# Row addition and modulation of a stage moved ahead of the fourteenth step's weights, with two load gates and the last conditioning pairs set one step later

## Chip, core and metric

The kernel runs on one core of one Trainium2 chip. The metric is the device time in microseconds (us) of one launch. Before the change three runs gave 1219.78, 1219.87 and 1222.44; the median is 1219.87.

## What is computed

One layer of a streaming encoder for 256 tokens of width 2048, in float32, modulated by one conditioning vector `c`. Cut to what matters here:

```python
c_act = silu(c)
mod = c_act @ w_ada + b_ada                     # 2048 x 12288
sh1, sc1, gt1, sh2, sc2, gt2 = split(mod, 6)
h = rms_norm(x, g_mix) * (1 + sc1) + sh1
proj = h @ w_in + b_in                          # rq, rk, rv, rg, aq, ak, av
ret = retention(rq, rk, rv, rg)
att = window_sink_attention(aq, ak, av, sinks)
x = x + gt1 * (concat(ret, att) @ w_out)
...                                             # feed-forward part and final norm
```

`h` needs columns of `sh1` and `sc1`, and so the product of `c_act` with the first 4096 columns of `w_ada`. The kernel computes these columns piece by piece while it already uses the pieces that are done.

## The kernel before, in words

**Steps.** The products with `w_in` run as numbered steps of 128x1024 weights. For each step SyncE (SP) loads the weights to `raw` (L368, 0.5 MB, eight slots), ScalarE (ACT) writes the rounded part `whi` (`hi`, L658), VectorE (DVE) the rest `wlo` (`lo`, L1014), and TensorE (PE) runs 24 matmuls of 256 columns: three passes (L1550, L1551, L1552) over eight column tiles. `whi` and `wlo` have four slots each. Steps are of three kinds in the part of interest: attention queries (`att_queries`, `load_queries`: steps 0, 2, 6, 8, 12, 15, ...), heads of the retention (`two_heads`, `load_heads`: steps 1, 3, 4, 5, 7, 9, 10, 11, 13, 14, ...), and later keys and values.

**Stages.** The 16 row tiles of `h` are made in five stages (`STAGE_K`: tiles 0-1, 2-3, 4-7, 8-11, 12-15). Stage 0 and 1 have one heads step for each of four groups, the later ones two. A heads step leaves its sums in PSUM, and `add_heads(stage, group)` on DVE (L1124) adds them to a copy in SBUF; the PSUM bank is needed again two head rows later, so `two_heads` waits on the semaphore `spill` that `add_heads` raises.

**Conditioning jobs.** GpSimd (POOL) loads `w_ada` in units of 0.5 MB (L532; unit (job, k), k = 0 to 15) into six or eight slots. Job 0 gives the columns for stages 0 and 1, job 1 those for stage 2, job 2 for stage 3, job 3 for stage 4. PE multiplies two units at a time with `c_act` (`first_pair`, L1662, for job 0; `ada_pair(job, n)`, L1679, n = 0 to 7), between steps. POOL loads the units of a later pair when PE has done an earlier one. When the eight pairs of a job are done, DVE adds the bias row (`pe_rows`, L1046; `first_rows`, L1039), PE sums rows into columns (`sum_columns`, L1623; `first_sums`, L1650), DVE writes scale and shift (`mod_cols`, L1064, L1066), and for each row tile of the next stage ACT modulates (`stage_in`, L676 and L679) and DVE makes the low part (`h_lo`, L1075). Units of later jobs that DVE multiplies itself (L1024) come in between (`lo_units`, `dve_unit`).

**What sets the order.** Every engine runs its own list in the order in which it is written, and waits on semaphores. SP's list has gates: `after_unit(job, k)` waits until that unit has landed, and everything behind it on SP waits too. In the lists before the change, DVE has between steps 10 and 13 of stage 1: `lo(11)`, `lo(12)`, `add_heads(1, 1)`, `lo(13)`, `add_heads(1, 2)`, `pe_rows(1)`. ACT makes `hi(13)` ahead of `stage_in(2)`. PE runs pairs 6 and 7 of job 1 behind step 10, then `sum_columns(1)`, then step 11.

Of the kernel before, what the change touches and what calls it, by code (L numbers as in the profile page):

```python
# [86 lines left out]
def build(nc, x, c, w_ada, b_ada, g_mix, w_in, b_in, sinks, w_out, g_ffn, w_up, w_conv, b_conv,  # L87
          w_down, w_final_ada, b_final_ada, g_final, rot, decay, masks, eye, out):
    ctx = ExitStack()
    with ctx:  # L90
# [167 lines left out]
        def raw_of(step):  # L258

            return raw[:, raw_slot(step), step % 2 * GW:(step % 2 + 1) * GW]  # L260
# [17 lines left out]
        def ada_slot(job, k):  # L278

            if job < 2:  # L280
                return k % (2 * RING)
            if job < JOB_SH2:
                return 2 + (KT * (job - 2) + k) % FRONT_SLOTS
            if job == JOB_SH2:
                return PE_SLOTS[k % 2]
            n = rows_before(job) + k
            return n % 2 if n < DVE_FIRST else n % RING

        def ada_of_slot(slot):
            return ada_raw[:, slot, :] if slot < RING else ada_more[slot - RING]  # L290

        def ada_value(job, k):

            if job < 2:
                return 16 * (2 * job + k // 8 + 1)
            if job < JOB_SH2:
                return 16 * (4 + (KT * (job - 2) + k) // FRONT_SLOTS + 1)
            if job == JOB_SH2:
                return 16 * ((4 + 2 * KT // FRONT_SLOTS) * (1 - k % 2) + k // 2 + 1)
            n = rows_before(job) + k  # L300
            if n < DVE_FIRST:
                return 16 * (4 + n // 2 + 1)
            before = 4 + DVE_FIRST // 2 if n % RING < 2 else 4 + 2 * KT // FRONT_SLOTS + 1
            return 16 * (before + (n - DVE_FIRST) // RING + 1)
# [34 lines left out]
        def _(sp):  # L339
# [24 lines left out]
            def load_step(step, src, k):  # L364

                if step >= 2 * RING:
                    sp.wait_ge(lo_ready, step - 2 * RING + 1)
                sp.dma_start(raw_of(step).rearrange("p (k n) -> p k n", k=k), src)\  # L368
                    .then_inc(front_in[step % (2 * RING)], 16)

            def load_queries(k):

                load_step(AQ_STEPS[k], w_in_k[:, k:k + 1, COL_AQ:COL_AQ + GW], 1)

            def load_heads(stage, group):

                col = (COL_RQ, COL_RK)[group // 2] + group % 2 * (GW // 2)
                for n, step in enumerate(SPILL_STEPS[stage][group]):
                    k = STAGE_K[stage][2 * n]
                    load_step(step, w_in_k[:, k:k + 2, col:col + GW // 2], 2)  # L380
# [5 lines left out]
            def after_unit(job, k):  # L386

                sp.wait_ge(ada_in[ada_slot(job, k)], ada_value(job, k))
# [7 lines left out]
            sp.wait_ge(xt_ps, 8)  # L396
            load_heads(0, 2)
            load_heads(0, 3)
            after_unit(0, 11)
            load_queries(2)  # L400
            load_heads(1, 0)
            after_unit(0, 15)
            load_queries(3)
            load_heads(1, 1)
            after_unit(1, 3)
# [3 lines left out]
            for stage in (2, 3):  # L409
                for group in range(4):  # L410
                    load_queries(STAGE_K[stage][group])
                    if stage == 2 and group == 0:
                        after_unit(1, 15)
                    load_heads(stage, group)
            load_keys_values(0)
            load_keys_values(1)
# [232 lines left out]
        def _(act):  # L649
            def hi(step):  # L650

                if step < STEP_RV:
                    act.wait_ge(front_in[step % (2 * RING)], 16 * (step // (2 * RING) + 1))
                else:
                    act.wait_ge(raw_in[raw_slot(step)], raw_value(step))
                if step >= RING:
                    act.wait_ge(step_done, step - RING + 1)
                nc.scalar.activation(whi[:, step % RING, :], raw_of(step), ACT.Copy).then_inc(hi_ready, 1)  # L658
# [9 lines left out]
            def hi_group(step0, start=0, stop=KT):  # L668
                for step in range(step0 + start, step0 + stop):
                    hi(step)  # L670
# [52 lines left out]
            def stage_in(stage):  # L723

                act.wait_ge(mod_ready, stage + 1)
                for k in STAGE_K[stage]:
                    modulate(k, 0, xT[:, k, :], 0, 0)
# [8 lines left out]
            hi_group(0, 5, 7)  # L736
            first_heads(1, 0)
            stage_in(1)
            hi_group(0, 7, 14)
            stage_in(2)  # L740
            hi_group(0, 14, 26)
            stage_in(3)
            hi_group(0, 26, 38)
            stage_in(4)
# [258 lines left out]
        def _(dve):  # L1003
# [8 lines left out]
            def lo(step):  # L1012
                dve.wait_ge(hi_ready, step + 1)
                nc.vector.tensor_tensor(wlo[:, step % RING, :], raw_of(step), whi[:, step % RING, :],  # L1014
                                        ALU.subtract).then_inc(lo_ready, 1)
# [57 lines left out]
            def h_lo(k, base):  # L1073
                dve.wait_ge(hhi_ready, base + k + 1)
                return nc.vector.tensor_tensor(hlo[:, k, :], mod_tmp[:, k % 2, :], hhi[:, k, :],  # L1075
                                               ALU.subtract).then_inc(hlo_ready, 1)
# [36 lines left out]
            def add_heads(stage, group):  # L1113

                which, h0 = group // 2, group % 2 * 2
                dve.wait_ge(step_done, SPILL_STEPS[stage][group][-1] + 1)
                if stage == 1:
                    dve.wait_ge(*((spill_act, spill_dve)[group % 2], 4 * which + 4))
                for h in (h0, h0 + 1):
                    n = 8 * (stage - 1) + 4 * which + h  # L1120
                    if stage > 1:
                        dve.wait_ge(spill, n - 8 + 1)
                    part = qk_part[which][:, h, :]
                    nc.vector.tensor_tensor(part if stage < 4 else qk_flat[which][:, h, :],  # L1124
                                            ps[:, SPILL_BANK[stage][4 * which + h], :], part, ALU.add).then_inc(spill, 1)
# [25 lines left out]
            lo(10)  # L1151
            add_heads(1, 0)
            lo(11)
            lo(12)
            add_heads(1, 1)
            lo(13)
            add_heads(1, 2)
            pe_rows(1)
            mod_cols(1, ADA_BANK[1], 0)
            for k in STAGE_K[2]:  # L1160
                h_lo(k, 0)
            add_heads(1, 3)
            for stage in (2, 3):
                first = AQ_STEPS[STAGE_K[stage][0]]
# [382 lines left out]
        def _(pe):  # L1547
# [120 lines left out]
            def ada_pair(job, n):  # L1668

                if n == 0:  # L1670
                    pe.wait_ge(mod_ready, 5 if job == JOB_SH2 else job)
                bank = ADA_BANK[job]
                for j in range(2):
                    k = 2 * n + j
                    slot = ada_slot(job, k)
                    pe.wait_ge(ada_in[slot], ada_value(job, k))
                    for b in range(2):
                        row = 32 * (2 * j + b)
                        last = nc.tensor.matmul(ps[row:row + 32, bank, :], c_pad[:, k, :],  # L1679
                                                ada_of_slot(slot)[:, b * 512:(b + 1) * 512],  # L1680
                                                start=n == 0, stop=True, skip_group_check=True)
                last.then_inc(ada_pe, 1)
# [71 lines left out]
            def att_queries(k):  # L1754

                pe.wait_ge(hlo_ready, k + 1)
                pe.wait_ge(lo_ready, AQ_STEPS[k] + 1)
                columns(AQ_STEPS[k] % RING, k, k == 0, lambda b: ps[:, AQ_BANK[b], :])
# [32 lines left out]
            for stage in (2, 3):  # L1791
                for group in range(4):
                    att_queries(STAGE_K[stage][group])
                    if group < 3:
                        ada_pair(stage, 3 * group)
                    else:
                        sum_columns(stage, ADA_BANK[stage], 0)
                    for i in range(2):
                        two_heads(stage, group, i)
                        if group < 2 or group + i == 2:  # L1800
                            ada_pair(stage, 3 * group + 1 + i)
            keys_values(0)
            keys_values(1)
            for k in STAGE_K[4]:
# [251 lines left out]
```

## Time and profile before

| | |
|---|---|
| time of the three runs | 1222.44, 1219.87, 1219.78 us |
| profiled execution: own time / span | 1221.27 / 1219.6 us |
| busy share of the span | PE 97%, DVE 74%, ACT 54%, POOL 15% |
| mean DMA rate | 281 GB/s |
| granted TensorE clock over the span | 0.988 |

How to read it: a share is an average over stages with different limits, so it says only that there is little idle time on PE to be had. In the profile's timeline each row has the start, the duration, the engine and line, the operation, and in brackets how long the engine had been idle and what ended that. In the table of windows the last three columns are the granted TensorE clock (1.00 is 2.4 GHz, 0.50 is 1.2 GHz), the busy share of the 16 DMA engines and the rate in GB/s.

### The profile page before, as it was taken

The page shows a single profiled execution, that of the slowest core. Times are in us where ns is not written, and L with a number is a line of the kernel's source. Part 1 is how long each engine was busy: PE and PEld are TensorE (multiplying, and loading weights), DVE is VectorE, ACT ScalarE, POOL GpSimd, SP SyncE. Part 2 cuts the span into 40 slices and gives each one's busy share as a digit, 9 for nine tenths or more (in the row PEclk, how much of TensorE's full clock was granted, in tenths as well). Part 3 has the DMA queues.
Part 4 walks back from the last instruction along what each step waited for, and adds up shares of the span by engine and source line. Part 5 has one row for each costly group of instructions (what it writes and reads, how often), then busy time and mean ns, then how long its engine had stood idle before and what let it go on. Part 6 is the DMA issues. An engine that isn't in the chain of part 4 may idle for free.

```text
span 1219.6 us, 19628 instructions
## 1 busy us (share of the span) xinstructions
PE 1177.9 (97%) x6800; PEld 986.6 (81%) x6800; DVE 899.0 (74%) x1111; ACT 656.4 (54%) x947; POOL 180.6 (15%) x307
## 2 busy tenths in 40 slices
PE   5979999999999999999999999999999999999995
PEld 3767879877888788888888888888888877888784
DVE  2435658798779787888787887887656666897886
ACT  5423325462746448566666565565655555545652
POOL 6333313121211110101011010100000000120101
PEclk9989999999999999999999999999999999999998
DMA  9999999999688894888878788886555457897841
GB/s 306 377 367 393 344 338 350 369 388 381 241 296 314 330 348 141 283 285 277 289 267 296 272 285 278 288 278 198 180 193 186 179 201 276 282 355 258 308 176 69
DMA packets 167478, 342.73 MB, mean 281 GB/s; under 512 B 10266, under 2 KB 103552, under 8 KB 166784
## 3 DMA queue, kind: packets, MB, share of 16 engines
q1 hardware_dynamic: 129072, 206.13, 48.9%
q0 software_dynamic: 37536, 134.30, 29.5%
q10 hardware_dynamic: 816, 1.58, 0.4%
q8 instruction: 34, 0.56, 0.2%
q14 instruction: 20, 0.16, 0.0%
HBM read 339.87 MB, written 2.10 MB: 280 GB/s over the span
## 4 chain that ended last, share of the span: by engine, by line
PE 87%; DMA 7%; DVE 2%; issue 1%; POOL 1%; ACT 1%; DVEq 0%; ACTq 0%; POOLq 0%
PE ps L1574 27%; PE ps L1550 14%; PE ps L1579 14%; PE ps L1552 14%; PE ps L1551 14%; DMA arena<-in_w_ada 4%; PE ps L1679 2%; DMA ada_raw<-in_w_ada 2%; DMA raw<-in_w_in 1%; DVE xb L1348 1%; POOL ada_raw L542 1%; DVE arena L1346 0%; PE ps L1856 0%; PE ps L1955 0%; PE ps L1641 0%
## 5 line engine op out<-in xcount | busy, mean ns | idle before, releaser
L665 ACT ACTIVATE whi<-raw 128x1024 fp32r<-128x1024 f32 x256 | 271.6, 1062 | 286.4 <-PE ps L1579 180.6
L1019 DVE TENSOR_TENSOR wlo<-raw,whi 128x1024 fp32r<-128x1024 f32 x256 | 312.0, 1223 | 103.9 <-ACT whi L665 103.9
L1574 PE MATMUL ps<-hh,whi 128*128 128x512 f32 x1408 | 353.0, 392 | 0.0
L1574 PEld LDWEIGHTS ps<-hh,whi 128*128 128x128 f32 x1408 | 253.2, 189 | 45.7 <-issue 0.4
L1550 PE MATMUL ps<-whi,hh 128*128 128x512 f32 x608 | 242.5, 399 | 1.3 <-DVE arena L1124 1.1
L658 ACT ACTIVATE whi<-raw 128x1024 fp32r<-128x1024 f32 x124 | 130.6, 1058 | 203.3 <-PE ps L1552 169.5
L1552 PE MATMUL ps<-whi,hh 128*128 128x512 f32 x608 | 237.6, 391 | 0.0
L1551 PE MATMUL ps<-wlo,hh 128*128 128x512 f32 x608 | 237.3, 390 | 0.0
L1024 DVE SCALAR_TENSOR_TENSOR acc<-ada_raw,c_act,acc 128x1024 f32<-128x1024 f32 (+1 forms) x176 | 225.2, 1279 | 10.8 <-DMA ada_raw<-in_w_ada 10.1
L1014 DVE TENSOR_TENSOR wlo<-raw,whi 128x1024 fp32r<-128x1024 f32 x124 | 151.0, 1220 | 73.4 <-ACT whi L658 73.4
L1579 PEld LDWEIGHTS ps<-hh,wlo 128*128 128x128 f32 x1408 | 192.1, 190 | 13.7
L1579 PE MATMUL ps<-hh,wlo 128*128 128x256 f32 x1408 | 196.3, 282 | 0.0
L1550 PEld LDWEIGHTS ps<-whi,hh 128*128 128x128 f32 x608 | 114.5, 188 | 32.4 <-issue 5.3
L1552 PEld LDWEIGHTS ps<-whi,hh 128*128 128x128 f32 x608 | 114.4, 188 | 24.5
L1551 PEld LDWEIGHTS ps<-wlo,hh 128*128 128x128 f32 x608 | 114.6, 189 | 23.5 <-issue 0.7
L532 POOL DMA_DIRECT2D ada_raw<-in_w_ada x132 | 74.0, 561 | 395.8 <-DVE acc L1024 359.8
L1550 PE MATMUL ps<-hh,whi 128*128 128x256 f32 x416 | 123.4, 297 | 3.1 <-DVE hh L1075 2.3
L1551 PE MATMUL ps<-hh,whi 128*128 128x256 f32 x416 | 119.5, 287 | 0.0
L1552 PE MATMUL ps<-hh,wlo 128*128 128x256 f32 x416 | 119.3, 287 | 0.0
L1550 PEld LDWEIGHTS ps<-hh,whi 128*128 128x128 f32 x416 | 82.5, 198 | 25.7 <-issue 25.7
L1552 PEld LDWEIGHTS ps<-hh,wlo 128*128 128x128 f32 x416 | 82.6, 199 | 0.0
L1551 PEld LDWEIGHTS ps<-hh,whi 128*128 128x128 f32 x416 | 82.6, 198 | 0.0
(161 smaller groups left out, 821.3 us busy)
## 6 DMA issues: line engine op xcount, KB each, us to landing
raw<-in_w_up SPq DMA_DIRECT2D x176, 512.0 KB, 4.4
ada_raw<-in_w_ada POOLq DMA_DIRECT2D x140, 512.0 KB, 6.9
raw<-in_w_down SPq DMA_DIRECT2D x44, 1024.0 KB, 6.3
ada_raw<-in_w_final_ada POOLq DMA_DIRECT2D x64, 512.0 KB, 5.1
arena<-in_w_ada POOLq DMA_DIRECT2D x52, 512.0 KB, 9.2
raw<-in_w_in SPq DMA_DIRECT2D x52, 512.0 KB, 9.0
raw<-in_w_in SPq DMA_DIRECT2D x16, 1024.0 KB, 8.8
raw<-in_w_out SPq DMA_DIRECT2D x16, 1024.0 KB, 7.4
```

The costliest lines, as they stand in the source:

```text
L532: pool.dma_start(dst, src).then_inc(ada_in[slot], 16)
L658: nc.scalar.activation(whi[:, step % RING, :], raw_of(step), ACT.Copy).then_inc(hi_ready, 1)
L665: nc.scalar.activation(whi[:, i % RING, :], raw_of(step0 + i), ACT.Copy).then_inc(hi_ready, 1)
L1014: nc.vector.tensor_tensor(wlo[:, step % RING, :], raw_of(step), whi[:, step % RING, :], ALU.subtract).then_inc(lo_ready, 1)
L1019: nc.vector.tensor_tensor(wlo[:, i % RING, :], raw_of(step0 + i), whi[:, i % RING, :], ALU.subtract).then_inc(lo_ready, 1)
L1024: nc.vector.scalar_tensor_tensor(a, w, c_col, a, ALU.mult, ALU.add).then_inc(ada_acc, 1)
L1550: nc.tensor.matmul(out_ap, lhs[0], rhs[0], start=start, stop=False, skip_group_check=skip)
L1551: nc.tensor.matmul(out_ap, lhs[0], rhs[1], start=False, stop=False, skip_group_check=skip)
L1552: return nc.tensor.matmul(out_ap, lhs[1], rhs[0], start=False, stop=True, skip_group_check=skip)
L1574: nc.tensor.matmul(bank_of(m), whi[:, slot, tile(m, j)], hh[:, k0 + j, :, :].rearrange("p i s -> p (i s)"), start=start and j == 0, stop=F ...
L1579: last = nc.tensor.matmul(bank_of(m)[:, 0:S], wlo[:, slot, tile(m, j)], hhi[:, k0 + j, :], start=False, stop=True, skip_group_check=True)
L1679: last = nc.tensor.matmul(ps[row:row + 32, bank, :], c_pad[:, k, :], ada_of_slot(slot)[:, b * 512:(b + 1) * 512], start=n == 0, stop=True, ...
```

## The change

It touches four lists. On SP, step 6 is gated on unit (0, 13) in place of (0, 11), step 7 is behind the gate on (0, 15) that stood between steps 7 and 8, and steps 13 and 14 are gated on unit (1, 13) in place of (1, 15). On DVE, `add_heads(1, 1)` goes ahead of `lo(12)`, and `lo(13)` behind `pe_rows(1)`, `mod_cols(1)` and the `h_lo` of stage 2. On ACT, `stage_in(2)` goes ahead of `hi(13)`. On PE, pairs 6 and 7 of jobs 2 and 3 go behind the two heads steps of group 2 in place of ahead of them and between.

```diff
             load_heads(0, 3)
-            after_unit(0, 11)
+            after_unit(0, 13)
             load_queries(2)
+            after_unit(0, 15)
             load_heads(1, 0)
-            after_unit(0, 15)
             load_queries(3)
...
                     if stage == 2 and group == 0:
-                        after_unit(1, 15)
+                        after_unit(1, 13)
                     load_heads(stage, group)
...
             stage_in(1)
-            hi_group(0, 7, 14)
+            hi_group(0, 7, 13)
             stage_in(2)
-            hi_group(0, 14, 26)
+            hi_group(0, 13, 26)
...
             lo(11)
+            add_heads(1, 1)
             lo(12)
-            add_heads(1, 1)
-            lo(13)
             add_heads(1, 2)
             pe_rows(1)
             mod_cols(1, ADA_BANK[1], 0)
             for k in STAGE_K[2]:
                 h_lo(k, 0)
+            lo(13)
             add_heads(1, 3)
...
                     att_queries(STAGE_K[stage][group])
-                    if group < 3:
+                    if group < 2:
                         ada_pair(stage, 3 * group)
-                    else:
+                    elif group == 3:
                         sum_columns(stage, ADA_BANK[stage], 0)
                     for i in range(2):
                         two_heads(stage, group, i)
-                        if group < 2 or group + i == 2:
-                            ada_pair(stage, 3 * group + 1 + i)
+                        if group < 3:
+                            ada_pair(stage, 3 * group + i + (group < 2))
```

DVE before, from `lo(11)` and `lo(12)` (the first row) to `add_heads(1, 3)` (the last):

```order
L1014 TENSOR_TENSOR wlo<-raw,whi 128x1024 [waits hi_ready] x2
L1124 TENSOR_TENSOR xb<-ps,xb 128x512 [waits spill_dve,step_done]
L1124 TENSOR_TENSOR xb<-ps,xb 128x512
L1014 TENSOR_TENSOR wlo<-raw,whi 128x1024 [waits hi_ready]
L1124 TENSOR_TENSOR gate<-ps,gate 128x512 [waits spill_act,step_done]
L1124 TENSOR_TENSOR gate<-ps,gate 128x512
L1046 TENSOR_TENSOR acc<-ps,acc 128x512 [waits ada_pe,bias_in]
L1064 COPY mod_col<-ps 128x4 [waits ada_red]
L1066 SCALAR_TENSOR_TENSOR mod_col<-ps,g_col 128x4 [waits dve_link]
L1075 TENSOR_TENSOR hh<-arena,hh 128x256 [waits hhi_ready] x4
L1124 TENSOR_TENSOR gate<-ps,gate 128x512 [waits spill_dve,step_done]
```

The same stretch of DVE in the changed kernel:

```order
L1014 TENSOR_TENSOR wlo<-raw,whi 128x1024 [waits hi_ready]
L1124 TENSOR_TENSOR xb<-ps,xb 128x512 [waits spill_dve,step_done]
L1124 TENSOR_TENSOR xb<-ps,xb 128x512
L1014 TENSOR_TENSOR wlo<-raw,whi 128x1024 [waits hi_ready]
L1124 TENSOR_TENSOR gate<-ps,gate 128x512 [waits spill_act,step_done]
L1124 TENSOR_TENSOR gate<-ps,gate 128x512
L1046 TENSOR_TENSOR acc<-ps,acc 128x512 [waits ada_pe,bias_in]
L1064 COPY mod_col<-ps 128x4 [waits ada_red]
L1066 SCALAR_TENSOR_TENSOR mod_col<-ps,g_col 128x4 [waits dve_link]
L1075 TENSOR_TENSOR hh<-arena,hh 128x256 [waits hhi_ready] x4
L1014 TENSOR_TENSOR wlo<-raw,whi 128x1024 [waits hi_ready]
L1124 TENSOR_TENSOR gate<-ps,gate 128x512 [waits spill_dve,step_done]
```

The split of step 13's weights (L1014) has moved from ahead of the row addition (L1046) to behind the four low parts (L1075), and now stands ahead of `add_heads(1, 3)`. The split of step 12 has moved behind `add_heads(1, 1)`, the first pair of L1124.

SP's loads from step 4 to step 16, as a difference; `ada_in3`, `ada_in5` and `ada_in7` are the gates on conditioning units, `lo_ready` the wait for a free slot of `raw`:

```order
 L368 DMA raw<-in_w_in 128x2x512 [waits xt_ps]
 L368 DMA raw<-in_w_in 128x2x512
-L368 DMA raw<-in_w_in 128x1024 [waits ada_in3]
-L368 DMA raw<-in_w_in 128x2x512
-L368 DMA raw<-in_w_in 128x1024 [waits lo_ready,ada_in7]
+L368 DMA raw<-in_w_in 128x1024 [waits ada_in5]
+L368 DMA raw<-in_w_in 128x2x512 [waits ada_in7]
+L368 DMA raw<-in_w_in 128x1024 [waits lo_ready]
```

Steps 6 and 7 now wait for later units, and step 8 follows step 7 without a gate of its own.

## Rows read from the trace of the kernel before

**Rows 1.** Page: the chain of work that ended last, shares by engine

```profile
PE 87%; DMA 7%; DVE 2%; issue 1%; POOL 1%; ACT 1%; DVEq 0%; ACTq 0%; POOLq 0%
```

**Rows 2.** Windows: busy time of each engine, granted clock, DMA share, GB/s

```profile
70.00:80.00 10.00, 8.19 (x67) 5.54 (x65) 3.10 (x4) 1.06 (x1) 2.97 (x5) 1.00 0.91 325
83.20:93.30 10.10, 7.50 (x35) 7.51 (x36) 4.84 (x11) 4.91 (x10) 1.46 (x2) 0.50 1.03 397
100.00:110.00 10.00, 10.00 (x80) 7.12 (x79) 4.17 (x5) 3.17 (x3) 3.22 (x5) 1.00 1.04 390
130.00:150.00 20.00, 20.00 (x165) 17.22 (x163) 12.72 (x18) 9.65 (x14) 4.86 (x7) 1.00 0.87 317
```

**Rows 3.** Timeline of PE, stage 1 and the entry to stage 2

```profile
41.31 0.64 PE L1662 MATMUL ps<-arena,c_pad 128*32 128x256 f32 x8 [0.17 <-DMA arena<-in_w_ada]
...
47.38 0.64 PE L1662 MATMUL ps<-arena,c_pad 128*32 128x256 f32 x8 [1.53 <-DMA arena<-in_w_ada]
...
50.94 0.95 PE L1650 MATMUL ps<-ones,acc 128*128 128x1 f32 x8
...
74.06 0.36 PE L1550 MATMUL ps<-hh,whi 128*128 128x256 f32 x1 [0.84 <-DVE xb L1124]
...
77.11 1.92 PE L1679 MATMUL ps<-arena,c_pad 128*32 128x512 f32 x16
85.80 1.87 PE L1623 MATMUL ps<-pick,acc 128*128 128x2 f32 x8 [6.76 <-DVE acc L1046]
87.52 0.56 PE L1550 MATMUL ps<-hh,whi 128*128 128x256 f32 x1
```

**Rows 4.** Timeline of DVE, step 13 and the row addition

```profile
82.72 1.23 DVE L1014 TENSOR_TENSOR wlo<-raw,whi 128x1024 fp32r<-128x1024 f32 x1 [8.21 <-ACT whi L658]
83.86 1.28 DVE L1124 TENSOR_TENSOR gate<-ps,gate 128x512 f32<-128x512 f32 x2
85.06 0.68 DVE L1046 TENSOR_TENSOR acc<-ps,acc 128x512 f32<-128x512 f32 x1
```

**Rows 5.** Timeline of ACT, step 13 and step 14

```profile
81.63 1.06 ACT L658 ACTIVATE whi<-raw 128x1024 fp32r<-128x1024 f32 x1 [9.58 <-DMA raw<-in_w_in]
...
91.87 1.04 ACT L658 ACTIVATE whi<-raw 128x1024 fp32r<-128x1024 f32 x1
```

**Rows 6.** Step 13's load on SP (L368), from its issue to its landing

```profile
DMA to landing us min/median/max: 5.3/5.3/5.3
```

**Rows 7.** Timeline of PE, stage 2 at the full clock

```profile
96.02 1.07 PE L1679 MATMUL ps<-ada_raw,c_pad 128*32 128x512 f32 x8
97.02 0.39 PE L1550 MATMUL ps<-hh,whi 128*128 128x256 f32 x1
...
100.10 1.07 PE L1679 MATMUL ps<-arena,c_pad 128*32 128x512 f32 x8
...
108.22 1.06 PE L1679 MATMUL ps<-ada_raw,c_pad 128*32 128x512 f32 x8
...
131.36 0.95 PE L1623 MATMUL ps<-pick,acc 128*128 128x2 f32 x8
132.17 0.37 PE L1550 MATMUL ps<-hh,whi 128*128 128x256 f32 x1
```

**Rows 8.** Units on POOL: those of pair (2, 3), then two ahead of them

```profile
L532 POOL DMA_DIRECT2D ada_raw<-in_w_ada x2: 721/729/737, 97.4 to 98.1; - x2
...
DMA to landing us min/median/max: 7.9/8.6/9.2
...
ada_raw<-in_w_ada POOLq DMA_DIRECT2D x2, 512.0 KB, 14.4
```

**Rows 9.** Timelines of PE and DVE at the end of stage 3

```profile
173.32 1.05 PE L1679 MATMUL ps<-ada_raw,c_pad 128*32 128x512 f32 x4 [0.76 <-DMA ada_raw<-in_w_ada]
...
174.97 1.28 DVE L1024 SCALAR_TENSOR_TENSOR acc<-ada_raw,c_act,acc 128x1024 f32<-128x1024 f32 x1 [0.98 <-DMA ada_raw<-in_w_ada]
...
180.17 0.95 PE L1623 MATMUL ps<-pick,acc 128*128 128x2 f32 x8
```

## The prediction

> **What bounds the kernel now.** I read the chain of waits first: PE carries 87% of it and DMA 7% [rows 1], so a gain has to come from PE idle time or from slow PE time. Next I went through the windows. Between 70 and 80 us PE is busy for 8.19 of 10 us and DMA moves only 325 GB/s; from 83.2 to 93.3 us the granted clock is 0.50, that is 1.2 GHz; from 100 to 110 us PE is full, at 2.4 GHz, and DMA runs at 390 GB/s with a busy share of 1.04, which I take as all it can give [rows 2]. So there is one hole, and behind it two streams that are both full.
>
> The timelines show how the hole comes about. PE ends the last pair of job 1 at 77.11 + 1.92 = 79.03 us and starts the row sums at 85.80, after 6.76 us idle that a DVE addition ended [rows 3]. That addition (L1046, 0.68 us) started at 85.06, right behind `add_heads(1, 2)` at 83.86 and `lo(13)` at 82.72 [rows 4]. `lo(13)` had waited for `hi(13)`, and `hi(13)` for the landing of step 13's weights at 81.63 [rows 5], 5.3 us after their issue [rows 6]. The issue was gated on unit (1, 15), which therefore landed at 81.63 - 5.3 = 76.3 us. Nothing in the row addition needs step 13. It is an order on DVE, and PE pays for it twice: it waits 6.76 us and then works at the half clock until about 93 us.
>
> **The change, part by part.** Everything is counted against the profiled execution, 1221.27 us with a span of 1219.6; the median of the runs is 1.40 us lower, and I take the same gain off it.
>
> *Row addition ahead of `lo(13)`.* Behind pair 7, DVE has only the addition left; `add_heads(1, 2)` needs step 10, which ends before pairs 6 and 7 begin, so its 1.28 us lie beside those 1.92 us. From the start of the addition to the start of the sums took 85.80 - 85.06 = 0.74 us. The wait falls from 6.76 to 0.74: **6.02 us**.
>
> *Clock.* Waits of 1.53 us and 0.84 us on PE [rows 3] left the clock at 2.4 GHz; the wait of 6.76 us was followed by the 0.50 of 83.2 to 93.3 us. With 0.74 us left I expect no fall. The sums took 87.52 - 85.80 = 1.72 us at the low clock and 132.17 - 131.36 = 0.81 at the high one. Steps 11 and 12 took 96.02 - 87.52 = 8.50 us, where one step at the high clock takes 100.10 - 97.02 = 3.08 us [rows 7], two 6.16. Together 0.91 + 2.34 = **3.25 us**.
>
> *`add_heads(1, 1)` ahead of `lo(12)`.* The wait of 0.84 us at 74.06 was for its first head row [rows 3]; step 12 needs `lo(12)` only three steps later. **0.84 us**.
>
> *`lo(13)` and `hi(13)` behind the modulation.* What is late next is step 13. From the start of step 11 to the end of the four modulations on ACT took 91.87 - 87.52 = 4.35 us; then `hi(13)` 1.06, `lo(13)` 1.23 and the first head row of `add_heads(1, 3)`, half of 1.28, make 7.28 us. PE needs steps 11 and 12 (6.16) and pair (2, 0) (97.02 - 96.02 = 1.00), 7.16 us. **Minus 0.1 us**; the bounds are 0 and, if the second head row is waited for as well, minus 0.8.
>
> *Gates of steps 6 and 7.* Unit (0, 15), for which PE waited 1.53 us at 47.38, has less beside it and lands earlier; that gain ends where unit (1, 15), at 76.3 us, becomes the wait: PE now wants it in the last quarter of the pairs' 1.92 us, at 78.55, and 0.84 us earlier in the changed kernel, so at most 1.4 us is to be had. Against it: step 6's load now waits for unit (0, 13), which landed at 41.31. A lone load takes 5.3 us, which gives 46.6; with `hi` 1.06, `lo` 1.23 and the row addition 0.68 behind it, `first_sums(1)` can start at 49.6, earlier than the 50.94 of now. With the 9.2 us of a unit under load [rows 8] it would be 53.5, 2.6 us late. So plus 1.4 to minus 2.6; I take **0**, as 5.3 is the duration of the same kind of load.
>
> *Gate of steps 13 and 14.* Their loads, and the six behind them on SP, go out up to two units earlier and fill part of the hole in the DMA rate. PE does not wait for them any more. They run beside the units of pairs (2, 1) and (2, 2), priced below. POOL's list keeps its order; units of pairs (3, 1) and (3, 2) are issued when pairs 6 and 7 of job 2 are done, a step later than now, but stand three pairs ahead of their use: nothing.
>
> *Pairs 6 and 7 a step later.* In stage 2 the addition of job 2 follows `add_heads(2, 2)` on DVE anyway, 1.28 us beside the pair's 1.00: nothing. In stage 3 it counts, next.
>
> So PE could stand 6.02 + 3.25 + 0.84 - 0.1 = **10.0 us** earlier at step 13. Whether it can keep that is a matter of supply. The last unit of job 3 landed just when PE went on at 173.32 us, after a wait of 0.76 us [rows 9]: there DMA, not PE, set the time. All that lies ahead of it has to be moved in any case, and the rate that was not used is 10 x (390 - 325)/390 = 1.7 us in 70 to 80 and 20 x (390 - 317)/390 = 3.7 us in 130 to 150 us [rows 2]. If all of it is filled, that unit lands 5.4 us earlier. Behind it now come half a pair and two steps, and the sums at 180.17, 6.85 us after 173.32. In the changed order one step less follows the pair, but DVE becomes the wait: the unit that it multiplies itself came 1.65 us after (174.97 - 173.32), then its row 1.28, head rows 1.28, addition 0.74, 4.95 us in all. The gain at the sums of stage 3 is 5.4 + 6.85 - 4.95 = **7.3 us**. That is less than 10.0, and the 2.7 us between them also cover what pairs (2, 3) to (2, 5) may wait for in stage 2: their units took up to 9.2 us, two ahead of them 14.4 [rows 8], and the second of pair (2, 3), wanted at half a pair after 108.22 and landed at 98.1 + 9.2 = 107.3, has 1.4 us to spare. Behind stage 3 nothing is changed. **Forecast: 7.3 us**, 1221.27 to 1213.97 in the profiled execution, 1212.6 against the median.
>
> **Rivals.**
>
> *The supply is fixed (0.16).* Only the hole that the change itself touches is filled, 1.7 us, because the units of 130 to 150 us are released by PE and their latency stays. Then 1.7 + 6.85 - 4.95 = 3.6 us, 1216.3. For it speaks the share of 1.04 in 100 to 110 us, against it that those units are released earlier as well. The Trainium skill, "DMA: Bandwidth & Descriptors", section "Issuing engines are not separate DMA queues", says that transfers started by different engines end up on the same 16 DMA engines and interleave. By that rule a gate on SP orders bytes and makes none, which speaks against the change. The trace agrees so far: the two queues together give 390 to 397 GB/s [rows 2].
>
> *The supply keeps up (0.17).* Pairs that come a step later never wait, PE keeps 10.0 us and loses the 0.76 us wait too: 10.8 us, 1209.1; with 1.4 us from the early gates 1207.7. For it: 2.9 us of room per pair. Against it: the full rate.
>
> *The clock falls all the same (0.07)*, at a stop that I do not see, and the 3.25 us are paid elsewhere: 7.3 - 3.25 = 4.05, 1215.8.
>
> *Slower: the units starve (0.04).* Eight loads of SP go out early beside the units. PE takes a pair every 100.10 - 96.02 = 4.08 us, so a unit has to land every 2.04 us; those of pair (2, 3) did, 2.0 us apart (97.4 + 7.9 and 98.1 + 9.2) [rows 8]. If units came 3.0 us apart, 13 pairs of jobs 2 and 3 would wait 1.92 us each, 25 us, and the kernel would be 25 - 10 = 15 us slower, 1234.9. It decides from 2.42 us on (10 us over 26 units). Against it: SP's eight loads also stood beside the units (2, 1) and (2, 2) before.
>
> *The change does not do what it says (0.04).* The addition waits for pair 7 late, because unit (1, 15) lands behind the early loads of steps 13 and 14; then the time is that of before, 1219.9. A lone load needs 5.3 us to land, and that unit is only two behind the gate, so it should be through.
>
> **How the numbers follow.** Forecast 0.52, rivals as above. A change of under 0.3%, 3.66 us, cannot be told from none here, so faster means below 1216.2. Faster: 0.52 + 0.17, half of the fixed supply and two thirds of the clock case, 0.81. Within 0.3%: the other halves and the case of no effect, 0.15. Slower: 0.04. The range runs from the case of kept supply with half of the early gates, 1208.3, to a little above that of fixed supply, 1217.0, which leaves out the slow case, the idle one and the tails.
>
> **What would show it.** Right: the row sums of job 1 start under 1.5 us after pair 7; no 0.50 between 80 and 95 us; step 13 starts 9 to 10.5 us earlier than at 97.02; the wait ahead of stage 3's sums is DVE's, 1 to 2 us, and they start near 173 us. Wrong: a DMA wait ahead of pair (2, 3) of over 2 us, a clock fall before 180 us, or a first wait at `first_sums(1)` of over 2 us. If PE loses nothing in stage 3, the supply term was too small.

## The result, and the profile after

Eleven runs of the changed kernel have a median of 1217.37 us (1214.61 to 1218.89), eleven of the kernel before, taken beside them, 1222.24. The ratio is 0.9962, with a 95% interval from 0.9949 to 0.9974: 0.38% or 4.6 us faster (0.0038 x 1222.24), with the interval 3.2 to 6.2 us. The forecast of 7.3 us is a ratio of 0.9940, outside the interval, and the median lies 0.4 us above the range. So the sign was right and the size was not: some 60% of the gain came. The range was laid from the median of three runs, 1219.87; the eleven have 2.4 us more, and 4.6 us off the lower one would be 1215.2, inside the range, so the 0.4 us are a matter of the base; the miss in the gain is not. The profiled execution took 1218.0 us, its span is 1216.3.

The windows of the changed kernel, at the columns of [rows 2] (busy time of PE, its weight loads, DVE, ACT and POOL, then the granted clock, the DMA share and GB/s):

```profile
40.00:50.00 10.00, 9.94 (x96) 8.47 (x96) 2.79 (x5) 1.35 (x3) 4.60 (x7) 1.00 1.03 375
52.84:59.67 6.83, 6.83 (x31) 5.15 (x32) 2.74 (x6) 3.82 (x6) 1.47 (x2) 0.50 1.03 389
70.00:80.00 10.00, 10.00 (x82) 7.97 (x79) 4.04 (x5) 1.38 (x2) 4.80 (x7) 1.00 0.94 334
83.20:93.30 10.10, 8.81 (x74) 7.78 (x72) 5.58 (x11) 7.54 (x12) 5.84 (x10) 1.00 1.04 390
100.00:110.00 10.00, 9.05 (x66) 6.30 (x60) 4.50 (x5) 2.00 (x3) 2.83 (x4) 1.00 1.03 390
130.00:150.00 20.00, 20.00 (x162) 17.09 (x163) 12.11 (x17) 9.63 (x14) 6.32 (x10) 1.00 0.94 343
```

The stretch from 83.2 to 93.3 us, at 0.50 before, is at 1.00. But there is a new row with 0.50, from 52.84 to 59.67 us, in stage 1. The clock did not cease to fall; it fell 30 us earlier. (A stretch at 0.50 near 30 us stands in every kernel; the last section has it. The mean over the span is 0.988 before and after.)

PE's timeline at the places of [rows 3], [rows 7] and [rows 9] (start, duration, instruction, idle time and what ended it):

```profile
52.84 1.44 PE L1650 MATMUL ps<-ones,acc 128*128 128x1 f32 x6 [2.44 <-DVE acc L1039]
84.10 0.83 PE L1623 MATMUL ps<-pick,acc 128*128 128x2 f32 x6 [0.88 <-DVE acc L1046]
92.42 0.37 PE L1550 MATMUL ps<-hh,whi 128*128 128x256 f32 x1 [0.41 <-DVE gate L1124]
105.59 1.05 PE L1679 MATMUL ps<-ada_raw,c_pad 128*32 128x512 f32 x4 [0.95 <-DMA ada_raw<-in_w_ada]
177.39 0.83 PE L1623 MATMUL ps<-pick,acc 128*128 128x2 f32 x6 [0.69 <-DVE acc L1046]
```

Read it from above. `first_sums(1)` waited 2.44 us; before, at 50.94, it had not waited at all [rows 3]. The row sums of job 1 waited 0.88 in place of 6.76 us. Step 13 began at 92.42 instead of 97.02, 4.6 us earlier, where the prediction wanted 9 to 10.5. The second unit of pair (2, 3) was waited for, and the sums of stage 3 came 2.78 us earlier (180.17 before [rows 9]). Behind stage 3 little changes, and the span is 3.3 us shorter. Two of the prediction's own signs of being wrong are there: a first wait at `first_sums(1)` of over 2 us, and a fall of the clock behind it.

The chain of waits says where the first row comes from (start, duration, what):

```profile
42.02 7.83 DMA raw<-in_w_in
49.87 1.07 ACT whi L658
51.00 1.11 issue
52.84 1.87 PE ps L1650 x8
...
93.07 12.48 DMA ada_raw<-in_w_ada
105.59 1.05 PE ps L1679 x4
```

The first four rows are the gate of step 6. Its load goes out at 42.02 us, behind unit (0, 13), and lands 7.83 us later; then `hi(6)`, then on DVE `lo(6)` (it runs in the piece of 1.11 us that the chain calls "issue"), and behind `lo(6)`, since DVE runs its list in order, the row addition that PE waits for:

```profile
50.96 1.23 DVE L1014 TENSOR_TENSOR wlo<-raw,whi 128x1024 fp32r<-128x1024 f32 x1 [1.91 <-ACT whi L658]
52.10 0.68 DVE L1039 TENSOR_TENSOR acc<-ps,acc 128x512 f32<-128x512 f32 x1
```

It is the pattern that the change took away at step 13 (a row addition behind the low part of a step whose weights are late), made anew at step 6. First theory, then: the missing time was lost in stage 1, by this gate. The rival: the DMA supply of stages 2 and 3 sets the end, and whatever PE gains at the entry is cut back there.

### The profile page after: what moved, and what is told of

Its sections match the earlier page's. It is cut to its first block, busy times and chain, and to the rows that moved or that the text cites. A ratio compares the mean times of both kernels' runs of the same rounds, so it can differ in the third digit from the quotient of the medians.

```text
span 1216.3 us, 19627 instructions
## 1 busy us (share of the span) xinstructions
PE 1179.5 (97%) x6800; PEld 986.4 (81%) x6800; DVE 898.9 (74%) x1111; ACT 656.0 (54%) x947; POOL 180.3 (15%) x307
## 4 chain that ended last, share of the span: by engine, by line
PE 86%; DMA 7%; DVE 3%; issue 1%; POOL 1%; ACT 1%; DVEq 0%; ACTq 0%; POOLq 0%
PE ps L1574 27%; PE ps L1579 14%; PE ps L1550 14%; PE ps L1552 13%; PE ps L1551 13%; DMA ada_raw<-in_w_ada 3%; DMA arena<-in_w_ada 3%; PE ps L1679 2%; DMA raw<-in_w_in 1%; DVE acc L1024 1%; DVE xb L1348 1%; POOL ada_raw L542 1%; DVE arena L1346 0%; PE ps L1856 0%; PE ps L1955 0%
## 5 line engine op out<-in xcount | busy, mean ns | idle before, releaser
L1014 DVE TENSOR_TENSOR wlo<-raw,whi 128x1024 fp32r<-128x1024 f32 x124 | 150.9, 1219 | 56.5 <-ACT whi L658 56.4
```

## Experiments

All ratios are to the kernel before, with 95% intervals. The times are those of each profiled execution, in us; between two executions they scatter by about 1 us (`first_sums(0)`, ahead of everything that the change touches, starts at 24.3 to 25.4).

| kernel | ratio | `first_sums(1)` | half clock, 50 to 60 us | step 13 | sums of stage 3 |
|---|---|---|---|---|---|
| before | 1 | 50.94 | none | 97.02 | 180.17 |
| changed | 0.9962 (0.9949 to 0.9974) | 52.84 | 6.83 us | 92.42 | 177.39 |
| old early gates | 0.9952 (0.9935 to 0.9970) | 50.65 | none | 87.17 | 173.28 |
| rows ahead of `lo(6)` | 0.9945 (0.9928 to 0.9963) | 49.80 | none | 87.26 | 173.19 |
| step 6's old gate alone | 0.9948 (0.9934 to 0.9962) | 50.79 | none | 87.30 | 173.50 |
| gates only | 0.9994 (0.9981 to 1.0007) | 52.90 | 6.83 us | 92.02 | 180.19 |
| order only | 0.9973 (0.9964 to 0.9982) | 50.04 | none | 86.56 | 175.81 |
| old pairs | 0.9980 (0.9968 to 0.9992) | 52.23 | 3.41 us | 90.26 | 178.18 |

### Old early gates

```diff
-            after_unit(0, 13)
+            after_unit(0, 11)
             load_queries(2)
-            after_unit(0, 15)
             load_heads(1, 0)
+            after_unit(0, 15)
```

> The changed kernel with the gates of steps 6 and 7 where they stood before. First theory (the loss is in stage 1: step 6 lands late, lo(6) holds up the row addition, first_sums(1) waits 2.4 us and PE then works at half clock): first_sums(1) starts at 50.9 us as before, no half clock between 50 and 60 us, step 13 starts near 92.4 - 5.1 = 87.3 us, and the end is 7 us ahead of the kernel before, a ratio of 0.994. Second theory (the DMA supply of stages 2 and 3 sets the end, whatever PE gains at the entry): step 13 also starts near 87.3 us, but the waits ahead of pairs (2, 3) to (2, 5) grow by about 5 us and the end stays 3 to 5 us ahead of the kernel before, a ratio of 0.996 to 0.9975.

`first_sums(1)` waited for nothing, the clock stayed at 2.4 GHz, and step 13 came at 87.17 us, 5.25 earlier than in the changed kernel, as the first theory has it. The sums of stage 3 came 4.1 us earlier than in the changed kernel, and the ratio of 0.9952 lies between the two forecasts, nearer to the rival's range. The intervals of this kernel and the changed one overlap, so it is the traces that carry the verdict, and two of the runs that follow (rows ahead, step 6's old gate) are two other ways to the same end: the three kernels without the wait of over 2 us lie at 0.9945 to 0.9952, the one with it at 0.9962.

### The row addition ahead of `lo(6)`

```diff
             lo(5)
-            lo(6)
             first_rows(1)
+            lo(6)
             mod_cols(0, FIRST_BANKS[1], 0, 1)
```

> The changed kernel, early gates kept, with the row addition first_rows(1) ahead of lo(6) on VectorE. First theory: the addition follows lo(5) at 49.1 us and ends at 49.8, PE ends step 4 at 50.3 and starts first_sums(1) without a wait; no half clock between 50 and 60 us; step 13 starts near 86.7 us (5.1 us as without the early gates, and 0.7 us that unit (0, 15) lands earlier); end 7 to 8 us ahead of the kernel before, a ratio of 0.9935 to 0.9945, and below the kernel with the old early gates by 0 to 0.7 us. If the late landing of step 6 itself were the trouble, PE would wait ahead of step 6 instead, by some 2 us near 56 us, and the clock would fall there. Second theory: the stop in stage 1 goes as well, but the end stays at a ratio of 0.996 to 0.9975.

The gates stay, one instruction on DVE moves. DVE of this kernel:

```profile
47.32 1.22 DVE L1014 TENSOR_TENSOR wlo<-raw,whi 128x1024 fp32r<-128x1024 f32 x1
48.45 0.68 DVE L1039 TENSOR_TENSOR acc<-ps,acc 128x512 f32<-128x512 f32 x1
51.01 1.23 DVE L1014 TENSOR_TENSOR wlo<-raw,whi 128x1024 fp32r<-128x1024 f32 x1 [1.87 <-ACT whi L658]
```

and PE:

```profile
49.80 0.95 PE L1650 MATMUL ps<-ones,acc 128*128 128x1 f32 x8
87.26 0.36 PE L1550 MATMUL ps<-hh,whi 128*128 128x256 f32 x1 [0.41 <-DVE gate L1124]
168.31 1.05 PE L1679 MATMUL ps<-ada_raw,c_pad 128*32 128x512 f32 x4 [1.19 <-DMA ada_raw<-in_w_ada]
173.19 1.05 PE L1623 MATMUL ps<-pick,acc 128*128 128x2 f32 x8 [0.76 <-DVE acc L1046]
```

`lo(6)` is as late as in the changed kernel (51.01 against 50.96), and that costs nothing now: the addition is done ahead of it, PE starts the sums at 49.80 without a wait. Step 6 itself is not waited for (55.90 us, with no idle time ahead of it). But PE is 0.85 us ahead of the kernel with the old early gates at the sums (49.80 against 50.65) and no longer ahead at step 13. A part of it goes ahead of step 7, which waits for head rows that stand on DVE behind the low part of step 8:

```profile
60.53 0.36 PE L1550 MATMUL ps<-hh,whi 128*128 128x256 f32 x1 [0.51 <-DVE gate L1108]
```

It is the same pattern, small, at a third place. The ratio of 0.9945 is 6.7 us, and 6.98 us at the sums of stage 3. Of the two streams between, the windows show what is left of the holes:

```profile
52.84:59.67 6.83, 6.83 (x58) 5.16 (x57) 3.38 (x5) 3.75 (x6) 2.11 (x3) 1.00 1.04 391
70.00:80.00 10.00, 9.14 (x74) 6.43 (x73) 5.72 (x7) 1.76 (x2) 4.14 (x6) 1.00 0.96 357
130.00:150.00 20.00, 20.00 (x161) 16.12 (x160) 11.28 (x12) 6.41 (x7) 6.78 (x10) 1.00 1.04 388
```

With PE early, the window of 130 to 150 us, at 317 GB/s before [rows 2] and 343 in the changed kernel, is at 388: the hole that the prediction filled is filled here.

### Step 6's old gate alone

```diff
-            after_unit(0, 13)
+            after_unit(0, 11)
             load_queries(2)
```

> The changed kernel with the gate of step 6 alone back at unit (0, 11); step 7 stays behind the gate on (0, 15). First theory (step 6's load, and not that of step 7, holds up the row addition): step 6 lands by 47 us, lo(6) ends by 49 us, first_sums(1) starts within 0.3 us of the end of step 4, near 50.5 us, no half clock between 50 and 60 us, step 13 near 87.2 us, ratio 0.9940 to 0.9952. If step 7's later load mattered too, PE would wait over 1 us ahead of step 7 near 60 us, step 13 would come at 88 us or later and the ratio would be 0.9955 or above.

The wait at `first_sums(1)` was 0.44 us, no half clock, step 13 at 87.30 us, ratio 0.9948. So it is step 6's gate; step 7 behind (0, 15) costs nothing that this run can tell (step 13 at 87.30 against 87.17 us).

### Gates only

```diff
-            after_unit(0, 11)
+            after_unit(0, 13)
             load_queries(2)
+            after_unit(0, 15)
             load_heads(1, 0)
-            after_unit(0, 15)
...
-                        after_unit(1, 15)
+                        after_unit(1, 13)
```

> The kernel before with the three gates alone, no change on VectorE, ScalarE or PE. First theory: first_sums(1) starts at 52.8 us behind a wait of 2.4 us, half clock from 53 to 60 us, PE 5 us later than before at pairs (1, 2) to (1, 7); step 13's weights now land two units earlier, so lo(13) is done about when pair 7 ends near 84 us, the old wait of 6.8 us falls below 2 us and the half clock of 83 to 93 us is gone as well: step 13 starts 3 to 4 us earlier than at 97.02, and the end is 1 to 3 us ahead, a ratio of 0.9975 to 0.999. If the order on VectorE and ScalarE were what took the old wait away, that wait would stay over 4 us and the ratio would be 1.002 to 1.004.

This is the kernel before with SP's list alone changed:

```profile
52.90 1.77 PE L1650 MATMUL ps<-ones,acc 128*128 128x1 f32 x8 [2.12 <-DVE acc L1039]
84.18 0.27 PE L1623 MATMUL ps<-pick,acc 128*128 128x2 f32 x1 [0.89 <-DVE acc L1046]
```

Both first-theory rows are there: the wait in stage 1 and the half clock behind it, and, with the old order on DVE, no wait of 6.76 us any more. PE is 5 us later and step 13's load two units earlier, so `lo(13)` (78.87 us) is done before pair 7 is. Step 13 starts at 92.02 us, no later than in the whole change: **with the early gates, the new order on DVE and ACT has nothing left to take away at the entry.** Gates and order are two ways to remove the same wait. But the ratio is 0.9994, a gain that cannot be told from none, and the sums of stage 3 are at 180.19. The 5.0 us were given back: PE waited 1.26 and 1.07 us for the units of pair (2, 3), and it lost smaller amounts at the pairs behind that. The expectation was 1 to 3 us; 0.7 was measured (0.0006 x 1221.41), and its interval reaches from 2.3 us faster to 0.9 slower.

### Order only

The other half: the diff's parts on DVE and ACT, with SP's gates and PE's pairs as before.

> The kernel before with the new order on VectorE and ScalarE alone: all gates and pairs as before. By the prediction's terms PE comes to step 13 6.02 + 3.25 + 0.84 - 0.1 = 10.0 us earlier (87.0 in place of 97.02 us); no early gate holds it back and nothing is gained by pairs a step later, which the run with the old pairs put at 2.0 us. First theory (terms of the entry right, supply cuts them): no half clock between 50 and 95 us, step 13 at 87 us, waits of 3 to 5 us in stages 2 and 3 together, row sums of stage 3 near 180.17 - 5 = 175.2 us, ratio 0.9955 to 0.9965, that is about what the whole change gives. If the order alone were worth the whole 7.3 us of the forecast, the row sums of stage 3 come at 173 us, ratio 0.9940.

This run prices the prediction's first four terms by themselves. Step 13 starts at 86.56 us, 10.46 us earlier, where the terms gave 10.0, and the clock is at 1.00 throughout 50 to 95 us. Of the 10.46 us, 0.90 are there at `first_sums(1)` already (50.04 against 50.94), up to which this kernel's lists are those of the kernel before: that is scatter, and behind it the order gave 9.56 us. The sums of stage 3 are 4.36 us earlier and the ratio is 0.9973, less than was expected (0.9955 to 0.9965): of 10.46 us at the entry, 6.1 were cut. The profiled execution (1214.89 us) was the shortest of its eleven; the median is 1218.0.

### Old pairs

The changed kernel with PE's last two pairs of jobs 2 and 3 where they stood before.

> The changed kernel with pairs 6 and 7 of jobs 2 and 3 in their old places. If the last unit of job 3 sets the time in stage 3 (it landed at 172.55 us), it lands there again, PE waits for it some 1 to 3 us, and the row sums of stage 3 start 6.85 us behind it, near 179.4 us in place of 177.39: 2 us slower than the changed kernel, a ratio to the kernel before of 0.998. If supply does not bind there, PE comes to the pair without a wait and the ratio stays at 0.9962.

The ratio is 0.9980 as expected (2.2 us slower than the changed kernel), but not for the reason given alone. The wait at `first_sums(1)` was 1.63 us here, the half clock 3.41 us, so step 13 came 2.16 us earlier than in the changed kernel, and yet the sums of stage 2 (129.06 us against 129.37) had only 0.3 us left of it. From step 13 to the sums of stage 2 the kernels with old pairs lose 4.4 to 4.8 us of what they had gained at step 13 (order only, gates only, old pairs), those with the new places 2.6 to 3.4 (changed, old early gates, rows ahead, step 6's old gate). So the pairs a step later are worth about 1.5 us in stage 2 already, where the prediction put them at nothing, and the rest in stage 3.

### Four orders for what is left

On top of the kernel with the row addition ahead of `lo(6)`: (a) VectorE's units 0 and 1 issued behind the units of pair (2, 3); (b) `after_unit(3, 15)` on SP ahead of step 38; (c) both; (d) `after_unit(1, 15)` back ahead of steps 13 and 14.

```diff
-            dve_unit(0)
-            dve_unit(1)
...
             for n in range(3, PAIRS):
                 pair_units(2, n)
+                if n == 3:
+                    dve_unit(0)
+                    dve_unit(1)
```

```diff
             load_keys_values(1)
+            after_unit(3, 15)
             for k in STAGE_K[4]:
                 load_queries(k)
```

> The kernel with the row addition ahead of lo(6) (span 1210.9 us, ratio 0.9945), and VectorE's units 0 and 1 issued behind the units of pair (2, 3) in place of ahead of them. Third theory (part of the gain was lost because loads that are not needed yet stand ahead of those that PE waits for): the units of pair (2, 3) land near 94.3 and 96.4 us in place of 98.5 and 100.6, the wait of 1.07 us ahead of the second goes, pairs (2, 4) to (2, 7) do not wait, and PE stays 1.1 us earlier up to stage 3. Rival (the rate is full, every order gives the same): the wait of about 1 us appears again ahead of pair (2, 4) or (2, 5), or VectorE's unit 0 comes late and holds up lo(20). In stage 3 both expect the last unit of job 3 near 168.3 us again, so the end gains nothing by it: ratio 0.9945.

> The kernel with the row addition ahead of lo(6), and the loads of steps 38 to 41, of which 38 to 40 (1.5 MB, 3.9 us at 390 GB/s) landed ahead of unit (3, 15), gated on that unit. Third theory: unit (3, 15) lands near 165 in place of 168.27 us, the wait of 1.19 us ahead of it goes, the row sums of stage 3 start near 172.0 in place of 173.19 us, and the steps, needed from 180 us on, land in time: 1.2 us less, ratio 0.9935. Rival: the wait goes, but steps 38 to 41 land late or the wait turns up in stage 4 (where 1.03 us stands at 212.9 us): ratio 0.9945 or above.

> The kernel with the row addition ahead of lo(6), with both new orders: VectorE's units 0 and 1 behind pair (2, 3), and steps 38 to 41 gated on unit (3, 15). Third theory: both waits go, 1.07 + 1.19 = 2.3 us less at the row sums of stage 3 (170.9 us), ratio 0.9927. Rival (the rate is full and sets the end in any order): at most one of the two waits goes for good, ratio 0.9935 to 0.9945.

> The kernel with the row addition ahead of lo(6), and steps 13 and 14 gated on unit (1, 15) again, as in the kernel before. The prediction's step (this gate gives nothing, PE does not wait for those loads any more): step 13's load is issued near 77 in place of 74.4 us, lands by 83 us, in time for hi(13) near 84 us; the units of pairs (2, 0) to (2, 3) land up to 2 us earlier, and the time is the same, ratio 0.9945, or up to 1 us less as the wait of 1.07 us ahead of pair (2, 3) shrinks. If the early gate is what fills the hole in the DMA rate, the loads behind it land 2 to 3 us later, PE waits for them between 95 and 110 us, and the row sums of stage 3 come 1 to 3 us later: ratio 0.9955 to 0.997.

| kernel | ratio | step 13 | sums of stage 3 |
|---|---|---|---|
| (a) | 0.9955 (0.9939 to 0.9972) | 86.54 | 173.32 |
| (b) | 0.9947 (0.9929 to 0.9964) | 86.71 | 170.86 |
| (c) | 0.9940 (0.9920 to 0.9961) | 86.93 | 172.54 |
| (d) | 0.9949 (0.9934 to 0.9965) | 87.59 | 173.99 |

In (a) pair (2, 3) has its units in time, and pair (2, 4) waits instead, longer. PE and the window behind:

```profile
103.47 1.05 PE L1680 MATMUL ps<-arena,c_pad 128*32 128x512 f32 x4 [1.61 <-DMA arena<-in_w_ada]
105.42 1.07 PE L1680 MATMUL ps<-arena,c_pad 128*32 128x512 f32 x2 [0.90 <-DMA arena<-in_w_ada]
```

```profile
105.00:109.00 4.00, 3.58 (x13) 1.92 (x14) 0.56 (x1) 0.00 (x0) 1.35 (x2) 0.57 1.04 388
```

That is the rival's answer: at full rate another order moves the wait to the next pair (the line numbers are one higher in this kernel), and here the clock fell behind it. In (b) the order helps: PE comes to the sums of stage 3 with no wait for the unit and none for DVE, 2.33 us earlier than without the gate, though its sums of stage 2 came 1.5 us later (125.93 against 124.44). The times do not show it; its profile has the half clock at 101.6 to 105.0 and again at 292.8 to 299.6 us, where the kernel with the row addition ahead of `lo(6)` has none, and a wait of 1.71 us in stage 4 in place of 1.03, as its rival had it. (c) has the lowest median of all, 1212.63 us, but its interval holds the ratios of all the others, and 0.9940 is what its rival said. (d) differs in time by nothing that can be measured; its sums of stage 3 are 0.8 us later. None of the four is told from 0.9945; what the traces show, one of each kernel, is that the last wait in stage 3 can be taken away by an order, and that in stage 2 this one order does not do it.

## Why the prediction missed, step by step

**Row addition, clock, `add_heads(1, 1)`, `lo(13)`: held.** The wait of 6.76 us became 0.88 (0.74 was said), the half clock of 83 to 93 us went, the wait of 0.84 us at 74.06 went, and step 13 waited 0.41 us for the second head row, within the bounds of 0 to 0.8. Order only has the sum: 9.56 us behind `first_sums(1)` for 10.0. That gates only takes the wait of 6.76 us away as well, without the new order, the prediction did not see.

**Gates of steps 6 and 7: this step failed.** The prediction took 0, between plus 1.4 and minus 2.6; it was minus 5.1 (step 13 at 92.42 against 87.3 in the three kernels that avoid the wait). Two errors made it. The first: the duration of 5.3 us was that of step 13's load [rows 6], in a stretch that moved 325 GB/s [rows 2], and not that of a lone load. Step 6 loads between 37 and 50 us, and the trace of before had both the rate there and the duration of that very load:

```profile
40.00:50.00 10.00, 8.11 (x78) 5.99 (x77) 5.03 (x8) 2.82 (x4) 3.06 (x5) 1.00 1.04 379
```

```profile
raw<-in_w_in SPq DMA_DIRECT2D x1, 512.0 KB, 8.9
```

(the first row is a window of before, the second its DMA issue of step 6 at 36.83 us, with the time to landing at the end). A gate moved from 36.8 to 42 us meets the same full rate; it took 7.83. So the end that the prediction called a bound, 9.2 us, was near the likely value. The second: that bound carried no clock. A wait of over 2 us on PE was priced at itself. The sums started 52.84 - 50.94 = 1.9 us later; by pair (1, 1) PE was 60.96 - 55.89 = 5.07 us behind the kernel before, so 3.17 us more went with 6.83 us at half clock. The prediction drew the line for the clock between 1.53 and 6.76 us for one place, and did not ask it of the other. And the trace of before had a wait in between, at the entry to stage 0, with the half clock behind it (PE's row, then the window):

```profile
27.63 0.36 PE L1550 MATMUL ps<-hh,whi 128*128 128x256 f32 x1 [2.26 <-DVE hh L1075]
```

```profile
28.50:32.00 3.50, 3.50 (x19) 3.50 (x17) 2.29 (x2) 1.36 (x2) 2.69 (x4) 0.51 1.03 376
```

A wait of 2.26 us was followed by a half clock there, so a bound of 2.6 us of waiting had to be priced with the clock.

**Gate of steps 13 and 14: nothing.** Held as far as (d) can tell: the ratio differs by 0.0004, well inside the intervals, the sums of stage 3 by 0.8 us.

**Pairs a step later.** Right in sum, wrong in place. Order only and the kernel with the old early gates differ by 2.5 us at the sums of stage 3 (the gate that they differ in besides is worth 0.8 us in (d)'s trace), 1.9 was said; but about 1.5 us of it arise in stage 2.

**Supply.** The forecast was the sum 5.4 + 6.85 - 4.95: the last unit of job 3 lands 5.4 us earlier, and the sums follow it after 4.95 us in place of 6.85. In the changed kernel PE went on with that unit at 172.59 us, 0.73 us earlier than at 173.32, and the sums came 4.80 us later: it is the 5.4 that did not come. The size was right for the case it was made for: in the kernel with the row addition ahead of `lo(6)` the two are 5.01 (168.31 us) and 4.88, and the three kernels that do come to step 13 near 10 us earlier (9.7 to 9.9) have 6.67, 6.89 and 6.98 us at the sums of stage 3, where 7.3 was said. The form was wrong. It was written as a ceiling that lets a smaller gain through, and by that the changed kernel should have kept its 4.6 us; it kept 2.78. What the runs show is nearer to a fee: pair (2, 3)'s second unit, released by PE, goes out 98.1 - 93.07 = 5.0 us earlier than before [rows 8] and takes 12.48 in place of 9.2 us; with PE another 5 us earlier (the chain of the kernel with the row addition ahead of `lo(6)`) it takes 12.71:

```profile
87.91 12.71 DMA ada_raw<-in_w_ada
100.67 1.05 PE ps L1679 x4
```

Some 3 us go in either case, 2.6 and 2.8 up to the sums of stage 2, and PE's rows show where: from pair (2, 3) to pair (2, 4) PE took 6.07 us in the changed kernel and 6.18 in the other, 4.08 before (108.22 to 112.30). 0.95 and 1.07 of that is the wait; another 1.0 goes because the halves of the broken pair take 1.05 us each, where an unbroken pair takes 1.06 in all; and pair (2, 4) loses 0.6 more (1.64 and 1.66 us long). In the kernel with the row addition ahead of `lo(6)`:

```profile
98.55 1.05 PE L1679 MATMUL ps<-ada_raw,c_pad 128*32 128x512 f32 x4
100.67 1.05 PE L1679 MATMUL ps<-ada_raw,c_pad 128*32 128x512 f32 x4 [1.07 <-DMA ada_raw<-in_w_ada]
104.73 1.66 PE L1679 MATMUL ps<-arena,c_pad 128*32 128x512 f32 x8
```

PE itself releases that unit with pair (2, 0), so the wait comes with the unit's 12.5 us and not with the size of the gain. Why it takes 12.5 us and more in these kernels and 9.2 before, the runs don't settle.

The Trainium skill, "DMA: Bandwidth & Descriptors", section "Issuing engines are not separate DMA queues", was cited for transfers of different engines sharing the same 16 DMA engines. Gates only agrees with it: a change of SP's gates alone ends at 0.9994. It is no test of it, as that kernel also has the wait in stage 1.

**The rivals.** Neither of the two theories of the last section wins alone. In stage 1 the first holds: three ways round the wait bring step 13 to 87.2 to 87.3 us. Of these 5.1 us some 3.9 to 4.2 reach the sums of stage 3 in the traces. In the medians the three kernels are 1.2 to 2.1 us ahead of the changed one (0.9962 less 0.9952 and 0.9945, of 1222 us), which the intervals do not tell from none one by one; in the profiled executions nothing is given back behind stage 3: from its sums to the end of the span the changed kernel takes 1038.9 us, these three 1037.7 to 1039.6. How much of the 4 us is in the medians stays open. The rival holds for the rest: without the wait, 2.8 to 3.4 us of the 10 at step 13 are lost up to the sums of stage 2, at units that PE waits for. Of the prediction's rivals, "the clock falls all the same at a stop not seen" came true in its condition and near its price (3.25 us; 3.17 here), at a stop that had been seen and taken for harmless; its time, 1215.8 us, left out the wait itself. "The supply is fixed" gives 1216.3, near the measured time, but by chance: it wants 3.6 us at the sums of stage 3 however early PE is, and the three kernels without the wait have 6.7 to 7.0. The units did not starve, and PE kept no 10 us.

## What to carry to other kernels

When an instruction is moved ahead of late weights, look at once for every other place where the same instruction stands behind such weights, above all where the same change makes them later. Take a load's duration from its own issue or from the rate of its own stretch, not from the same kind of load in a stretch with room. And price a bound on a wait with the clock that may fall behind it, as the trace shows that next to other waits of that length.

## What was not expected of the hardware

A wait of 2.44 us on PE at 2.4 GHz (2.12 in gates only) was followed by 6.83 us at 1.2 GHz, one of 1.63 us (old pairs) by 3.41 us. One of 1.45 us in (d), at 173.99 us, was followed by 3.41 us from 176.22 on; one of 1.55 us in old pairs, at 165.68, one of 1.53 us in the kernel before [rows 3] and one of 1.19 us in the kernel with the row addition ahead of `lo(6)` by none. So the length of the wait alone does not tell. The same wait of 2.25 to 2.35 us near 28 us, ahead of the first step, stands in all twelve traces; the half clock beside it lasts 3.41 us in the kernel before and in order only, and 6.83 us, from inside the wait on, in the ten others, though nothing that differs between the kernels has run by then. Two waits 2 us apart, 1.61 and 0.90 us, brought a fall in (a); 1.26 and 1.07 us in gates only did not. Near 300 us the kernels before and changed are at 0.50 for 3.4 us, with nothing that the change touches there; the kernel with the row addition ahead of `lo(6)` is not. By the 3.17 us that 6.83 us at half clock cost in stage 1, such a piece of 3.4 us costs some 1.6 us, an estimate, which is of the size of the differences between runs of one kernel.
